# The scan of a state-space mixer: outputs in two halves, staged matrices in two buffers, rotation tables formed ahead in the MLP

**Profiler page.** One profiled execution on the slowest core, in us unless ns is written; L12 is line 12 of the kernel. 1 busy time (PEld: TensorE's weight loads), 2 busy tenths in 40 slices (PEclk: granted clock), 3 DMA queues, 4 the chain that ended last, 5 costly groups with the idle time before them and its releaser, 6 DMA issues. The chain is left out here.

```text
span 3965.2 us, 47057 instructions
## 1 busy us (share of the span) xinstructions
PE 3749.0 (95%) x18178; PEld 3110.0 (78%) x18178; DVE 2275.7 (57%) x3599; ACT 1645.4 (41%) x2239; POOL 1104.5 (28%) x646
## 2 busy tenths in 40 slices
PE   7999799989799999999999999998999998789998
PEld 6888677768688888888878888886778887677886
DVE  6555445344366666755457777776555465855353
ACT  5555454444322234544444444445543223434222
POOL 1222122144244443333344444442020003502002
PEclk9999999899899999999999999999999999999999
DMA  4111011055134444355588888882023332132331
GB/s 177 56 51 54 24 59 43 11 191 196 59 126 126 132 130 187 114 197 204 197 269 268 263 265 268 267 266 72 32 75 97 103 97 63 34 95 74 101 96 64
DMA packets 226410, 515.87 MB, mean 130 GB/s; under 512 B 23792, under 2 KB 98800, under 8 KB 224016
## 3 DMA queue, kind: packets, MB, share of 16 engines
q1 hardware_dynamic: 203968, 408.89, 32.3%
q0 software_dynamic: 18720, 68.17, 5.3%
q10 hardware_dynamic: 3504, 35.85, 2.2%
HBM read 438.64 MB, written 69.21 MB: 128 GB/s over the span
## 5 line engine op out<-in xcount | busy, mean ns | idle before, releaser
L1349 PE MATMUL peer_banks<-peer_h_parts,peer_w_parts 128*128 128x512 f32 x3456 | 801.1, 392 | 13.9 <-POOL peer_w_parts L1542 13.9
L1349 PEld LDWEIGHTS peer_banks<-peer_h_parts,peer_w_parts 128*128 128x128 f32 x3456 | 646.9, 188 | 146.9 <-POOL peer_w_parts L1542 14.1
L1349 PE MATMUL peer_banks<-peer_act_parts,peer_w_parts 128*128 128x512 f32 x3072 | 697.9, 390 | 9.4 <-DVE peer_act_parts L1838 9.4
L1349 PEld LDWEIGHTS peer_banks<-peer_act_parts,peer_w_parts 128*128 128x128 f32 x3072 | 577.7, 188 | 129.6 <-issue 9.8
L1542 POOL TENSOR_TENSOR peer_w_parts<-slots,peer_w_parts 128x1024 fp32r<-128x1024 f32 x144 | 344.5, 2393 | 570.7 <-ACT peer_w_parts L1670 570.7
L1349 PE MATMUL ffn_ps<-h_parts,ffn_w_parts 128*128 128x512 f32 x1920 | 450.2, 396 | 19.6 <-DVE h_parts L2445 10.9
L1670 ACT ACTIVATE peer_w_parts<-slots 128x1024 fp32r<-128x1024 f32 x272 | 286.9, 1055 | 390.9 <-PE peer_banks L1349 389.5
L1349 PEld LDWEIGHTS ffn_ps<-h_parts,ffn_w_parts 128*128 128x128 f32 x1920 | 364.9, 190 | 103.6 <-DVE ffn_w_parts L2289 15.6
L1349 PE MATMUL ffn_ps<-ffn_hidden,ffn_w_parts 128*128 128x512 f32 x1920 | 439.8, 391 | 2.3 <-DVE ffn_hidden L2352 2.3
L1349 PEld LDWEIGHTS ffn_ps<-ffn_hidden,ffn_w_parts 128*128 128x128 f32 x1920 | 361.5, 188 | 79.1 <-issue 3.9
L175 POOL TENSOR_TENSOR peer_slab<-peer_slab 128x1024 f32<-128x1024 f32 x96 | 236.7, 2466 | 335.2 <-ACT peer_slab L182 334.8
(11 more groups left out here) (546 smaller groups left out, 5419.3 us busy)
## 6 DMA issues: line engine op xcount, KB each, us to landing
slots<-in_peer_u SPq DMA_DIRECT2D x128, 512.0 KB, 3.6
slots<-in_peer_v SPq DMA_DIRECT2D x128, 512.0 KB, 4.8
slots<-in_mlp_w SPq DMA_DIRECT2D x128, 512.0 KB, 3.5
peer_slab<-in_w_mod POOLq DMA_DIRECT2D x96, 512.0 KB, 4.2
peer_acts<-h SPq DMA_DIRECT2D x128, 256.0 KB, 2.4
peer_gates<-peer_slab ACTq DMA_DIRECT2D x16, 2048.0 KB, 16.6
peer_slab<-peer_acts SPq DMA_DIRECT2D x128, 256.0 KB, 5.1
peer_slab<-peer_gates SPq DMA_DIRECT2D x128, 256.0 KB, 5.5
```

What stands on the lines that cost most here:

```text
L1349: last = nc.tensor.matmul(out, w(a, k), x(b, k), start=start and k == ks[0] and n == 0, stop=stop and k == ks[-1] and n == 2)
```

**Timings so far.**

| what | value |
|---|---|
| time, median of three runs | 3967.69 us (3964.88 to 3970.22) |
| the profiled execution: its time, its span | 3967.14 us, 3965.2 us |
| TensorE, VectorE, ScalarE, GpSimd busy | 95%, 57%, 41%, 28% of the span |
| scan's first steps, 3356.0 to 3393.6 us: granted TensorE clock | 0.77 |
| scan's middle, 3393.6 to 3451.2 us (57.6 us): TensorE, VectorE, GpSimd busy; granted clock | 47.82, 55.57, 36.93 us; 1.00 |
| scan's end, 3451.2 to 3475.0 us (23.8 us): TensorE, VectorE busy; granted clock | 11.92, 14.80 us; 0.78 |
| MLP before the scan, 3170 to 3270 us: TensorE, VectorE, GpSimd busy | 100.00, 67.81, 6.16 us |

**Computes.**

```python
def s5_mixer(h, w_in, ...):
    u = h @ w_in                                     # 512 positions, 64 groups of 16 channels
    ...
    mag = jnp.exp(lr * dt)
    ab_re, ab_im = mag * jnp.cos(li * dt), mag * jnp.sin(li * dt)
    ...
    bu = einsum('blgc,gpc->blgp', u32, bb)           # real and imaginary, 64 states a group
    x[t] = ab * x[t - 1] + bu[t]                     # complex, by associative_scan
    y = einsum(xr, c_re) - einsum(xi, c_im) + d_skip * u32
    g = jax.nn.gelu(y)
    z = g * jax.nn.sigmoid(g @ w_glu + b_glu)
    return z @ w_out

def sq_relu_mlp(h, w1, b1, w2, b2):
    a = jax.nn.relu(h @ w1 + b1)
    return (a * a) @ w2 + b2
```

**Change tried.** The rotation tables of all eight steps are formed by VectorE inside the MLP, two in each of the last two tiles of its first half and one in each of four tiles of its second half, into two pairs of buffers. GpSimd sends them to HBM (4 MB in all); in the scan the sync engine loads three of them among the loads of the inputs and each further one when its buffer is free. GpSimd only clears buffers in the scan. The staged input matrices have two buffers instead of one, and ScalarE stages a step earlier, in another order. TensorE puts the first two of a step's four output tiles ahead of inputs and taps of two steps on, and the last two behind them. VectorE's order in the scan is as it was.

```diff
@@ ffn, GpSimd, after the first normalization
+                if j == 0 and S is not None:
+                    for i in range(KT):
+                        eng.wait_ge(turn_ready, 2 * i + 2)
+                        for k in range(2):
+                            eng.dma_start(S.turns[i, k], (turn_pairs[i % 2])[k]).then_inc(turn_out[i % 2], 16)
+                    for s in turn_out:
+                        eng.wait_ge(s, 16 * KT)
@@ ffn, VectorE
+            def turn_table(i):
+                if i == 0:
+                    dve.wait_ge(functions_done, 5)
+                if i >= 2:
+                    dve.wait_ge(turn_out[i % 2], 32 * (i // 2))
+                ca = [S.ca[:, k, i * 4:i * 4 + 4, :].unsqueeze(3).to_broadcast([P, 4, LA, LB]) for k in range(2)]
+                cb = [S.cb[:, k, i * 4:i * 4 + 4, :].unsqueeze(2).to_broadcast([P, 4, LA, LB]) for k in range(2)]
+                r = [x.rearrange("p (q a b) -> p q a b", a=LA, b=LB) for x in turn_pairs[i % 2]]
+                q = K.h[:, 6, :].rearrange("p (q a b) -> p q a b", a=LA, b=LB)
+                for k, op in enumerate((ALU.subtract, ALU.add)):
+                    st.do(V.tensor_tensor(r[k], ca[k], cb[0], ALU.mult))
+                    st.then(V.tensor_tensor(q, ca[1 - k], cb[1], ALU.mult))
+                    V.tensor_tensor(r[k], r[k], q, op).then_inc(turn_ready, 1)
+                    dve.wait_ge(turn_ready, 2 * i + k + 1)
...
+                elif h == 0 and k > 5:
+                    turn_table(2 * k - 12)
+                    turn_table(2 * k - 11)
...
                         hidden_tile(1, i)
+                        if S is not None and i in (1, 5, 9, 13):
+                            turn_table(4 + i // 4)
@@ ssm_scan
-        bst = ph.sb("bst", [P, 2, 4 * SL, 32])
+        bst = ph.sb("bst", [P, 2, 2, 4 * SL, 32])
-        tmp = ph.sb("tmp", [P, 4, SC])
@@ sync
+            def turns(i):
+                sp.dma_start(rot[:, i % 3].rearrange("p k q c -> p k (q c)"), S.turns[i].rearrange("k p t -> p k t")).then_inc(turn_in[i % 3], 16)
             for i in range(KT):
                 for s in range(SL):
                     sp.dma_start(us[32 * s:32 * s + 32, i * 4:(i + 1) * 4, :], channels(u, i, s)).then_inc(u_in[i], 16)
+                if i < 3:
+                    turns(i)
...
             for i in range(KT):
                 if i + 2 < KT:
                     shifted(i + 2)
+                if i + 3 < KT:
+                    sp.wait_ge(rotated, i + 1)
+                    turns(i + 3)
@@ GpSimd
-            for i in range(KT):
-                b = i % 3
-                if i >= 3:
-                    eng.wait_ge(rotated, i - 2)
-                if i >= 2:
-                    eng.wait_ge(scanned, i - 1)
...
-                for k, (x, op) in enumerate(((1, ALU.subtract), (0, ALU.add))):
-                    st.do(G.tensor_tensor(r[k], ca[k], cb[0], ALU.mult))
-                    st.then(G.tensor_tensor(q, ca[1 - k], cb[1], ALU.mult))
-                    G.tensor_tensor(r[k], r[k], q, op).then_inc(rot_done, 1)
-                    eng.wait_ge(rot_done, 2 * i + k + 1)
@@ TensorE
             def taps(i):
                 pe.wait_ge(c_staged, i + 1)
+                pe.wait_ge(bt_stored, i + 1)
...
-            def outputs(i):
+            def outputs(i, ts):
                 par = i % 2
-                if i >= 2:
-                    pe.wait_ge(yb_done, i - 1)
-                pe.wait_ge(k_out[i % 3], 16 * (SL - 1) * (i // 3 + 1))
-                for t in range(4):
+                if ts[0] == 0:
+                    if i >= 2:
+                        pe.wait_ge(yb_done, i - 1)
+                    pe.wait_ge(k_out[i % 3], 16 * (SL - 1) * (i // 3 + 1))
+                for t in ts:
...
-                last.then_inc(y_done, 1)
+                if ts[-1] == 3:
+                    last.then_inc(y_done, 1)
...
             for i in range(KT):
                 if i + 2 < KT:
                     transposed(i + 2)
+                outputs(i, (0, 1))
+                if i + 2 < KT:
                     inputs(i + 2)
                     taps(i + 2)
-                outputs(i)
+                outputs(i, (2, 3))
@@ ScalarE
-                else:
-                    act.wait_ge(k_done, i)
+                elif i >= 2:
+                    act.wait_ge(k_done, i - 1)
...
+            stage_b(0)
             for i in range(2):
-                stage_b(i)
                 store_b(i)
+                stage_b(i + 1)
                 stage_c(i)
                 store_taps(i)
             for i in range(KT):
                 if i + 2 < KT:
-                    stage_b(i + 2)
                     store_b(i + 2)
                     stage_c(i + 2)
-                    store_taps(i + 2)
+                if i + 3 < KT:
+                    stage_b(i + 3)
                 if i:
                     gelu(i - 1)
+                if i + 2 < KT:
+                    store_taps(i + 2)
             gelu(KT - 1)
@@ VectorE
-                dve.wait_ge(rot_done, 2 * i + 2)
+                dve.wait_ge(turn_in[i % 3], 16 * (i // 3 + 1))
```

More of the change, by code:

```diff
@@ L1931, in ffn @@
         if S is not None:
-            prm_in, angles_ready, functions_done = ph.sems("prm_in", "angles_ready", "functions_done")
+            prm_in, angles_ready, functions_done, turn_ready = ph.sems("prm_in", "angles_ready", "functions_done", "turn_ready")
+            turn_out = ph.sems("turn_out0", "turn_out1")
             bc = K.h[:, 0:4, :].rearrange("p a (q c) -> p a q c", c=16)
@@ L1936, in ffn @@
             prm = K.h[:, 7, 12 * NST:15 * NST].rearrange("p (m q) -> p m q", q=NST)
+            turn_pairs = ((K.h[:, 4, :], K.h[:, 5, :]), (total[:], rest[:]))
             dt, mg, th, th4, sin_t, cos_t, den, rden, cre, cim, ta, tb = [small_w[:, i, :] for i in range(12)]
@@ L2989, in ssm_table_memory @@
     S.steps = table("s_steps", [P, LB])
+    S.turns = nc.dram_tensor("ssm_turns", (KT, 2, P, T), F32, kind="Internal").ap()
     return S
@@ L3017, in ssm_scan @@
         y_ps = ph.banks("y_ps", 2)
[L3018 to L3021, removed]
+        (zeroed, b_staged, c_staged, bt_done, bt_stored, w_done, w_read, rotated, y_done, yb_done, g_done, v) = ph.sems(
+            "zeroed", "b_staged", "c_staged", "bt_done", "bt_stored", "w_done", "w_read", "rotated_back", "y_done",
+            "yb_done", "gelu_done", "v")
+        k_done, k_stored, c_zeroed = ph.sems("k_done", "k_stored", "c_zeroed")
+        turn_in = ph.sems("turn_in0", "turn_in1", "turn_in2")
         k_out = ph.sems("k_out0", "k_out1", "k_out2")
@@ L3057, in _ @@
         def _(eng):
-            st = Steps(eng, gp)
             G = nc.gpsimd
@@ L3087, in transposed @@
                         last = nc.tensor.transpose(b_ps[:, k * T + t * P:k * T + (t + 1) * P],
-                                                   bst[:, k, t * SL:(t + 1) * SL, :].rearrange("p s c -> p (s c)"), K.ident[:])
+                                                   bst[:, i % 2, k, t * SL:(t + 1) * SL, :].rearrange("p s c -> p (s c)"), K.ident[:])
                 last.then_inc(bt_done, 1)
@@ L3105, in taps @@
                 pe.wait_ge(c_staged, i + 1)
+                pe.wait_ge(bt_stored, i + 1)
                 for t in range(4):
                     for k in range(2):
-                        last = nc.tensor.matmul(b_ps[0:32, t * P:(t + 1) * P], bst[:, k, t * SL + SL - 1, :],
+                        last = nc.tensor.matmul(b_ps[0:32, t * P:(t + 1) * P], bst[:, i % 2, k, t * SL + SL - 1, :],
                                                 ct[:, i % 3, 2 * k, t, 0:SL, :].rearrange("p s c -> p (s c)"), start=k == 0, stop=k == 1)
                 last.then_inc(k_done, 1)
-            def outputs(i):
+            def outputs(i, ts):
                 par = i % 2
-                if i >= 2:
-                    pe.wait_ge(yb_done, i - 1)
-                pe.wait_ge(k_out[i % 3], 16 * (SL - 1) * (i // 3 + 1))
-                for t in range(4):
+                if ts[0] == 0:
[3 more added lines that the diff above has]
+                for t in ts:
                     at = par * T + t * SC
@@ L3146, in stage_b @@
                     act.wait_ge(zeroed, 2)
-                else:
-                    act.wait_ge(k_done, i)
+                elif i >= 2:
+                    act.wait_ge(k_done, i - 1)
                 for r, c in halves:
-                    last = A(bst[r, :, :, c], S.bp[r, :, i * 4:(i + 1) * 4].rearrange("p k q s c -> p k (q s) c"), ACT.Copy)
+                    last = A(bst[r, i % 2, :, :, c], S.bp[r, :, i * 4:(i + 1) * 4].rearrange("p k q s c -> p k (q s) c"), ACT.Copy)
                 last.then_inc(b_staged, 1)
@@ L3224, in scan @@
                                                    ALU.mult, ALU.add))
-                st.sync(scanned)
+                st.sync()
             def finish(i):
```

**After the run.** About level: a run takes 0.18% more time than it did.

The changed kernel takes 3976.29 us (median of 17 runs, 3971.21 to 3979.62), the kernel before 3969.49 us in runs beside it (17 runs, 3964.73 to 3972.78): a ratio of 1.0018, with a 95% interval of 1.0012 to 1.0025. It is slower by about 7 us, and outside the predicted range of 3956 to 3973 us. The profiled execution of the changed kernel took 3975.66 us, with a span of 3974.0 us against 3965.2 us before.

What follows compares the result with a forecast made beforehand. In the scan no engine alone was taken to set the pace. Nothing from the middle or MLP, about 1 us from the start and 2.7 us from the end gave about 4 us less: 3964 us, within 3956 to 3973.

Steps and rivals of the forecast that it cites:

- The circle: Scan, each step: first outputs, inputs, taps, second outputs, finish and turn back follow one another; 11.98 us against 11.48 before.
- nothing from the middle: Middle steps of the scan: the change was expected to bring no gain or loss there.
- The start: Start of the scan: about 1 us gained, as staging no longer follows the taps.
- the delay of the shifts: Start of the scan: three table loads delay the taps' shifts, counted within the gain of about 1 us.
- The end: Last steps of the scan: about 2.7 us gained, step 6's outputs running in 4.5 instead of 7.2 us.
- The MLP was free: MLP: 48 table operations on VectorE, some 33 us, charged nothing beside 42.7 us idle, as TensorE is busy throughout.
- a stall of the MLP: MLP, rival: two tables in a row, twice, exhaust the weight tiles' lead; some 12 us, giving 3976 us; slower 0.12.
- Taking GpSimd's tables out of the scan: Scan: GpSimd's rotation tables share VectorE's time, so VectorE falls behind TensorE; the change removes them.

**Why the prediction was wrong.**

The prediction gave 3964 us, a gain of about 4 us; the time is 3976.29 us, beside 3969.49 us of the kernel before, a loss of about 7 us. The main cause of the loss is the new order of TensorE: it makes TensorE wait 2.39 us in each of the five middle steps of the scan for VectorE's turn back (which rotates the scanned states back), and behind that wait it runs at a lower granted clock. With that wait filled by ten products of constants, the rest as changed, the kernel took 3968.11 us, level with before; with the order alone put into the kernel before, it took 3976.01 us, as great a loss.

- **The circle was foreseen, and its length at full clock was nearly right.** The prediction saw that half of the outputs, inputs, taps, the other half, the finish and the turn back now follow one another in a circle, and put it at 11.98 us a step. With the wait filled it measured 11.84 us.
- **The step that failed: "nothing from the middle".** The prediction charged the middle nothing, and its 11.98 us took every product at a length which it has before the change where the granted clock is 1.00. After the change the five middle steps had 0.87, and took 13.47 us each; the five together took 67.34 us instead of 60.84, which is 6.5 of the 6.7 us by which the scan grew. With the wait filled the five took 59.19 us, so at full clock nothing would have been lost there. Eight products of an output tile take 1.91 us in the half behind the wait and 1.05 us in the other half of the same step; the granted clock is 0.50 of full speed around the first and 1.00 around the second, the levels of 1.2 and 2.4 GHz. The trace of before held a warning: after a wait of 6.72 us the outputs of step 6 took 7.2 us instead of 4.55. It also held a row that misled: step 7's outputs ran at a granted clock of 1.00 behind a wait of 3.26 us, and the prediction took its 3.45 us from the last output to the next, and its 4.55 us of outputs, from there. It used step 6 as a gain to come at the end, and didn't ask whether the wait that it had itself derived would act like step 6's or like step 7's when it comes in every step. The Trainium skill describes such a return of the low clock under "TensorE: Matmul & The Clock Gate", section "HAM oscillation — how this bites in real kernels": a wait in every turn of a loop can throttle TensorE again each time, so that each turn starts slow. The trace agrees that the low clock comes back in each of the five steps, with 0.87 over the middle and 1.00 once the wait is filled. It differs in two points: the example in the Trainium skill has waits of about 3 to 5 us for a DMA, and here 2.39 us was enough; and the products right behind the wait still ran in part or wholly at full speed, so that it was the second output tile that was slow in all five steps.
- **The start: a gain of 1 us was forecast, a loss of 1.2 us measured.** TensorE waited 1.91 us for the shifted taps, which the sync engine issued behind the loads of inputs and tables, and the first outputs then ran at the lower clock (1.91 us for eight products). GpSimd's longer clearing, which the first staging waits for, put the start back by another 0.85 us. The prediction named the delay of the shifts but gave it too little, and put the clearing at nothing.
- **The end: 2.7 us were forecast, 1.0 us measured.** The outputs of step 6 took 6.2 us, not 4.5, as part of them ran at the lower clock behind a wait of 3.26 us; step 7's ran at full speed behind one of 3.32 us.
- **The MLP was free, as forecast.** VectorE formed the eight tables there in time that it had spent waiting, and the MLP's length changed by less than 0.2 us in 422. The rival that the prediction named, a stall of the MLP, did not occur; that its time, 3976 us, was the measured one is chance.
- **Taking GpSimd's tables out of the scan helped VectorE, as forecast.** VectorE's additions behind the turn of the inputs, up to 1.75 us each beside GpSimd, take 0.69 us after. The Trainium skill says in the "GPSIMD Engine Reference", section "Specifications", that GpSimd shares its interfaces to SBUF with VectorE, with contention for VectorE's instructions that read two operands from it; the traces agree, with these times. But that time was not on the circle: VectorE waited 1.88 us in each step for the last outputs. With the outputs whole again and everything else as changed, the kernel took 3965.8 us (ratio to before 0.9993, interval 0.9984 to 1.0002), so the rest of the change alone is level with before, or a little under.

What the change lacked is shown by the changed kernel with the turn back put ahead of the finish of the step before, and two buffers for its result: 3950.84 us, a ratio of 0.9954 (0.9939 to 0.9970) to before. It opens the circle, four of the five middle steps fall to about 9.57 us, and the clock stays at 1.00. These two edits were made together, since with one buffer the last outputs would still be reading what the turn back overwrites; what either is worth alone wasn't tried.

**What to carry to other kernels.**

When work is reordered, write down the circle that each step must go round, across engines, and look where the engine that used to be busy now stands still. A wait of TensorE that recurs in every step can cost more than its length: work the step out with the products behind it at their full speed and at their slow duration from the same trace, and let the range hold both. Before splitting a stage in two, check whether a consumer of its last half (here a finish, and a single buffer) stands ahead of the work which feeds its next first half.

**What the runs showed of the hardware.**

A wait of 2.39 us for the turn back was enough to lower the clock in each of the five middle steps, where waits of 1.11 and 0.84 us in a step (the outputs whole again) or one of 1.55 us (the turn back ahead of the finish) left the products behind them at full speed. The length alone does not decide it: with only the order changed, two steps had pauses of 2.10 and 2.11 us, and the clock fell in the first (eight products in 1.77 us, the step 13.47 us) and not in the second (1.06 us, 11.84 us); and the last step's outputs ran at full speed behind 3.32 us. What decides it stays open. Ten products of constants, 2.40 us, held the clock and paid for themselves with 1.63 us a step. Each of them was two matrix instructions in the trace, 0.12 us apiece, so that twenty took 4.63 us and the step 13.65 us, no better than the 13.47 us with the low clock.
